# A different merged order of the mixer stage's four streams of work items

**Profile.** The page is one execution under the profiler, slowest core; times in us unless marked ns, Lnnn a source line. Parts: engine busy times, 40 slices in busy tenths (PEclk is TensorE's granted clock), DMA queues, the critical chain, the costliest instruction groups (busy, mean ns, idle before and its releaser), DMA issues.

```text
span 659.2 us, 11370 instructions; the slowest of 8 cores (651.3 to 659.2 us)
## 1 busy us (share of the span) xinstructions
PE 603.2 (92%) x4844; PEld 553.8 (84%) x4844; DVE 275.2 (42%) x590; ACT 186.6 (28%) x421; POOL 62.7 (10%) x93
## 2 busy tenths in 40 slices
PE   0996999999999989979999898999999889999995
PEld 0794998899998978978778886886878789999995
DVE  2858424565015145338735614755742541110003
ACT  1742010753335243431112233135344111110001
POOL 1006112000000110034310000001100000000000
PEclk9997899999999999998969877899999989999998
DMA  8505214134302020223000001030003799999600
GB/s 242 176 29 156 95 52 139 57 118 169 98 0 65 1 65 1 88 60 111 1 1 1 33 2 65 1 129 1 1 3 117 220 317 293 308 334 328 239 2 35
DMA packets 23570, 68.46 MB, mean 104 GB/s; under 512 B 3672, under 2 KB 5216, under 8 KB 21600
## 3 DMA queue, kind: packets, MB, share of 16 engines
q1 hardware_dynamic: 22944, 64.98, 30.1%
q0 software_dynamic: 288, 2.10, 1.1%
q10 hardware_dynamic: 288, 0.66, 0.4%
HBM read 66.10 MB, written 1.63 MB: 103 GB/s over the span
## 4 chain that ended last, share of the span: by engine, by line
PE 80%; DVE 10%; ACT 3%; DMA 3%; issue 2%; SPq 0%; POOL 0%; DVEq 0%; ACTq 0%
PE ps L2267 9%; PE ps L2253 8%; PE ps L621 8%; PE ps L623 7%; PE ps L622 7%; PE ps L1304 5%; PE ps L703 5%; PE ps L1330 4%; DMA buffer<-in_x 3%; PE ps L2042 2%; PE ps L1272 2%; PE ps L2242 1%; PE ps L732 1%; PE ps L1561 1%; PE ps L1804 1%
## 5 line engine op out<-in xcount | busy, mean ns | idle before, releaser
L621 PE MATMUL ps<-h_hi,w_in_split 128*128 128x344 f32 (+1 forms) x168 | 58.1, 346 | 17.8 <-DVE h_lo L540 17.3
L621 PE MATMUL ps<-w_in_split,h_hi 128*128 128x256 f32 (+1 forms) x224 | 68.0, 303 | 1.1 <-DVE w_in_split L616 1.1
L623 PE MATMUL ps<-w_in_split,h_lo 128*128 128x256 f32 (+1 forms) x224 | 66.0, 295 | 0.0
L622 PE MATMUL ps<-w_in_split,h_hi 128*128 128x256 f32 (+1 forms) x224 | 66.0, 295 | 0.0
L2267 PE MATMUL ps<-buffer 128*128 128x136 f32 x512 | 59.5, 279 | 0.0
L2267 PEld LDWEIGHTS ps<-buffer 128*128 128x128 f32 x512 | 59.4, 190 | 0.0
L622 PE MATMUL ps<-h_lo,w_in_split 128*128 128x344 f32 (+1 forms) x168 | 56.4, 336 | 0.0
L623 PE MATMUL ps<-h_hi,w_in_split 128*128 128x344 f32 (+1 forms) x168 | 56.1, 334 | 0.0
L2253 PE MATMUL ps<-buffer 128*128 128x136 f32 x448 | 52.3, 279 | 1.3 <-DVE buffer L2348 1.3
L2253 PEld LDWEIGHTS ps<-buffer 128*128 128x128 f32 x448 | 52.0, 190 | 1.5 <-DVE buffer L2348 1.5
L621 PEld LDWEIGHTS ps<-h_hi,w_in_split 128*128 128x128 f32 (+1 forms) x168 | 32.8, 195 | 21.2 <-issue 17.3
(11 more groups left out here) (297 smaller groups left out, 986.0 us busy)
## 6 DMA issues: line engine op xcount, KB each, us to landing
buffer<-in_w_up SPq DMA_DIRECT2D x8, 2048.0 KB, 28.7
buffer<-in_w_down SPq DMA_DIRECT2D x8, 2048.0 KB, 28.8
buffer<-in_w_in SPq DMA_DIRECT2D x9, 1024.0 KB, 6.8
buffer<-in_w_in SPq DMA_DIRECT2D x17, 512.0 KB, 6.8
buffer<-in_x SPq DMA_DIRECT2D x3, 1376.0 KB, 17.0
buffer<-in_w_out SPq DMA_DIRECT2D x4, 1024.0 KB, 5.2
buffer<-in_const_c SPq DMA_DIRECT2D x1, 1408.0 KB, 8.9
buffer<-in_x SPq DMA_DIRECT2D x1, 544.0 KB, 6.9
```

The source lines that it names most:

```text
L621: pe.matmul(out, a_hi, b_hi, start=first, stop=False)
L622: pe.matmul(out, a_hi, b_lo, start=False, stop=False)
L623: return pe.matmul(out, a_lo, b_hi, start=False, stop=last)
```

**Starting point.**

- median of 3: 660.9 us (659.8 to 660.97)
- the profiled execution: 661.29 us, span 659.2 us on core 2
- spans of the cores: 651.3 to 659.2 us
- TensorE (PE) busy: 603.2 us, 92% of the span
- VectorE (DVE), ScalarE (ACT), GpSimd (POOL) busy: 275.2, 186.6, 62.7 us
- chain that ended last: PE 80%, DVE 10%, ACT 3%, DMA 3%

**Task.**

```python
h = _rms(x, P['norm_mix_pre'])
proj = jnp.einsum('btd,dc->btc', h, P['w_in'])
o_hg, hg_S = _hgrn2(...)       # gated linear recurrence
o_rw, rw_S, rw_shift = _rwkv7(...)
# rwkv7, per token: sa = S @ (-kk_t)
#   S = S * w_t + outer(sa, kk_t * a_t) + outer(v_t, k_t);  y_t = S @ r_t
o_sb = _sb_blocks(...)         # stick-breaking attention, also over 1024 cached keys
o_gla, gla_S = _gla(...)       # gated linear attention
mix = jnp.concatenate([o_hg, o_rw, o_sb, o_gla], axis=-1)
x = x + _rms(jnp.einsum('btc,cd->btd', mix, P['w_out']), P['norm_mix_post'])
h2 = _rms(x, P['norm_ffn_pre'])
u = jnp.square(jax.nn.relu(jnp.einsum('btd,df->btf', h2, P['w_up'])))
x = x + _rms(jnp.einsum('btf,fd->btd', u, P['w_down']), P['norm_ffn_post'])
```

**Modification.** The string `MERGED` is replaced by another one with the same letters: 129 `i`, 72 `o`, 31 `c` and 8 `p`. So the items and the order inside each stream stay, and only their interleaving is different, on every engine that walks the list.

```diff
-MERGED = ("iiooiooiioiiooiiiiiiooiioiiiioiioioioiiiiciioiiocoiiociciioicooiiiiiiiociioioiiioiioiciioiioiiii"
-          "oiocoiiooioiciooiiccioiiiiciiiiiiicoiioiiocociocoiiiioicioiociioiiiioocoiioioooiiiociooiioioiioi"
-          "ioociiiiciiiiooiciioiiooiicoocicocoocpcpppcpcppp")
+MERGED = ("iiooiociiiiiiiiiiiiioioioiiioiioiioiioiioiicoiicoiiiooioiiioiiiiociiiiiiioiiooiicicioiociiociooc"
+          "iooioiioioiooiiooocicocoiocoioiiiociiciociiciiooiiiiiiioioiciiooiioiioioicooiiocoiooiocioiiiioii"
+          "ciioioiiiciiooiiiooiciiooiioiiicoocpcpcpcppcpcpp")
 STAGE_C = mixer_stage()
```

**After the run.** New time over old: 0.9898, so faster.

With the new order the kernel takes 0.9898 of the time before, 95% interval 0.9874 to 0.9922. On the 660.45 us median of before, that is 653.7 us, 6.7 us less. Two executions took 653.57 and 653.78 us.

The account below looks back on a forecast made before the run. The prediction took TensorE to bound the kernel in the mixer stage. From 660.9 us it took off 3 us of idle time, with the clock unchanged on average, for 658 us, range 650 to 666 us.

Parts of the forecast that it names:

- TensorE bounds the stage; the change can only alter its waits and its clock.: Mixer stage, 290 to 500 us: TensorE busy 196.2 of 210 us, 13.8 us idle; no instruction added or removed.
- The waits of the opening stay.: Start of the mixer stage: first RWKV chunks pass VectorE in either order, two waits of 1.5 us on its masked product.
- A third of the 8.7 us of idle time behind 330 us goes, 3 us.: Mixer stage behind 330 us: a third of TensorE's 8.7 us idle time taken as saved, 3 us.
- Fewer early items of the other mixers relieve VectorE and leave filler for the thin stretches.: Early mixer stage: VectorE and GpSimd relieved, busy 31 and 20 of 40 us; filler for 330 to 410 us, 5.7 us idle.
- The clock stays the same on average.: Mixer stage: TensorE's clock unchanged on average; full clock would have saved about 22.5 us between 290 and 440 us.
- Thirteen RWKV items in a row may wait four times for 1.5 us.: Near the start, no filler: four VectorE handovers of 1.5 us plus low clock, about 666 us; slower by over 0.2%: 0.33.

**Why the prediction was right, and where it was too small.**

The main cause of the 6.7 us is that TensorE waits less for VectorE and ScalarE in the mixer stage. From the first product of that stage to the last of the output projection, the slowest core idled 13.3 us before and 6.8 us after, with the same 2072 products and the same 22.2 us of missing clock (width times the share of the clock that was not granted), and this stretch became 5.2 us shorter. The profiled spans differ by 7.5 us; 2.35 us of that lie ahead of the stage, where nothing was changed, and the start of the stage differs by as much between cores of one execution. Two runs show that the order of the items sets the waits. In the new order, four pairs of items that depend on each other were put close together again, as they stand in the old one: 4.4 us of idle time came back (mean of the cores, 300 to 500 us), and the kernel took 0.9998 of the time before. In the old order, six items were moved by a few places: 4.8 us more idle time, and 5.9 us more time, part of which is 3.4 us more missing clock on the slowest core.

- "TensorE bounds the stage; the change can only alter its waits and its clock." Right. No instruction was added (11370 in both), and the six other orders of the same items that were timed with an interval stand, with the old one, in the order of their idle time.
- "The waits of the opening stay." Right: 1.5 us for VectorE's masked product and 1.7 us (now 2.0 us) for GpSimd. But the prediction put two waits of 1.5 us on the masked product there, and only one is in the opening, at about 292 us. The other stood at 413 us, at a later chunk, and the new order removed it.
- "A third of the 8.7 us of idle time behind 330 us goes, 3 us." This is the term that was mis-sized. It fell from 8.7 to 2.9 us, 5.8 us or two thirds. That is 2.8 of the 4 us by which the forecast of 658 us was high. The share was a guess. The waits that made up most of the 8.7 us stood in the trace one by one (1.5, 1.5, 1.3, 1.0, 0.9, 0.8 and 0.5 us), and each stood at one place of the list, so its neighbours could have been looked up in the new string.
- "Fewer early items of the other mixers relieve VectorE and leave filler for the thin stretches." Only half of it. The thin stretches did fill up: from 330 to 410 us TensorE idles 2.6 us, against 5.7 us, and the first 117 of the 240 items alone, in the new order, gave 5.9 us. But filler as such is not what fills them: with more items put between four producers and their consumers, the old order became 5.9 us slower. What mattered in the wait that was tried by itself is which work stands ahead of the producer in VectorE's list. With an item of the cached attention (`d_e`) behind the masking of an RWKV chunk (`front` 5) that it does not need, TensorE waited 4.7 us for it; with these two items swapped, 1.4 us. This agrees with the Trainium skill, "TensorE: Matmul & The Clock Gate", section "Architectural detail: the array is 16× 32×32, not 1× 128×128", which says that VectorE's and ScalarE's queues are strictly first in, first out.
- "The clock stays the same on average." Right for the slowest cores, whose missing clock in the stage is 22.2 us both before and after. That nothing in the rows spoke for a change is no mechanism, so this was luck in part: on the slowest cores of the other orders that were run it came out between 20.5 and 25.6 us. The mean of the eight cores did move, from 0.91 to 0.93 of the clock between 300 and 500 us, but the time is that of the slowest.
- "Thirteen RWKV items in a row may wait four times for 1.5 us." They did not; the one wait among their products is 0.16 us, for ScalarE. Two chunks take turns in this run of items. Each item is 8 products, about 1 us together, so a line of 16 below is one item of each chunk, and the products of one chunk cover VectorE's 0.4 to 0.7 us for the other. The 6 us of that path were the waits alone; its low clock had no term. In the trace after, the products stand end to end:

```profile
303.63 1.95 PE L1330 MATMUL ps<-buffer 128*128 128x128 f32 x16
305.50 2.05 PE L1304 MATMUL ps<-buffer 128*128 128x128 f32 x16
307.39 1.95 PE L1330 MATMUL ps<-buffer 128*128 128x128 f32 x16
309.25 2.05 PE L1304 MATMUL ps<-buffer 128*128 128x128 f32 x16
```

How much time a microsecond of idle time costs can be read from cores of different orders that have the same 22.2 us of missing clock. From the new order to the slowest of these (the old one with its items moved), the stage idles 8.2 us more and is 8.5 us longer. On two cores of one execution with the same 15.0 us of idle time, 22.2 and 25.6 us of missing clock went with 235.8 and 239.1 us. Over all 64 cores of the eight traces a fit by least squares gives 0.91 and 0.85 us of length for each us of the two, with no core more than 1.5 us off. So both cost nearly one for one, which single pairs of cores need not show: swapping the two items back (4.7 to 1.4 us) took 2.9 us of idle time from the slowest core and only 0.5 us from the length of its stage. Where a run gained or lost more than its idle time (5.9 us of time for 3.5 us of idle time, with the first 117 items new), the missing clock and the start of the stage, which no order changes, are the first places to look. What stays open is what sets the missing clock: in the execution just named it ranged from 13.7 to 25.6 us between the cores. The intervals of the timings of these runs, 2.4 to 4 us to either side, also leave the single differences of 2 to 3 us between runs uncertain.

**What to carry to other kernels.**

When several engines walk one list in order, an item's place on the bound engine is only half of the matter. On this kernel it paid to look at what stands ahead of its producer in the other engine's list, above all work there that itself waits for later products, or long blocks that nobody waits for. Read the waits one by one and look up the neighbours of each, and expect that a wait which is only pushed away can come back at the next consumer, as 1.5 and 1.0 us became 3.0 us when the first consumer was moved away. Aiming at single waits was not enough: with two changes of VectorE's list that took waits of 1.5 and 1.0 us nearly out of the old order, a new one of 1.45 us came right behind, the idle time fell by 0.9 us, and no gain in time showed. When two orders are compared by their slowest cores, take the idle time and the missing clock of the changed stage apart first, and set aside what differs ahead of it.

**What the runs showed of the hardware.**

In this kernel half clock was granted to a busy TensorE too. In the order after, core 3, TensorE was busy for 30.00 of 30 us from 410 to 440 us, at a granted clock of 0.79, and one 10 us piece of it had the clock at its lower level throughout (0.50, that is 1.2 GHz):

```profile
410.00:420.00 10.00, 10.00 (x47) 7.98 (x47) 3.41 (x7) 1.68 (x5) 0.00 (x0) 0.50 0.59 210
```

The granted clock is 1.00 up to 405 us and 0.50 from 406 to 422 us. Just before it fell, from 402 to 405 us, TensorE had run two groups of 24 products of 8 columns each (0.87 us a group), with six products of 128 columns between them, and then waited 0.59 us for VectorE. Whether these products or the wait brought the clock down was not tried.
